# A two-block transformer kernel on one core: three changes in the order and split of VectorE and TensorE work

## The edit

Three edits. At the start, the first half of the low part of the fourth slot comes before the adds of the first squares and the second half after them; before, both came after. In the pooling stage, ScalarE and VectorE make the operand of the first pooled group after the split of slot 8 of the stage instead of slot 7. In the norm behind the feed-forward stage (`base == 12`), VectorE leaves the sums of y's squares in two tiles instead of adding them into one, and TensorE sums both with a matmul each.

```diff
--- before.py
+++ after.py
@@ -340,8 +340,9 @@
     split_lo(c, dve, 2)
     for q in range(6, PAIRS):
         low(q)
+    lo_part(c, dve, 3, 0)
     h_squares_dve(c, dve, st, 0, cols)
-    split_lo(c, dve, 3)
+    lo_part(c, dve, 3, 1)
 
 
 def begin_act(c, act, cols, g_pre):
@@ -533,8 +534,9 @@
 
 def y_sums_begin_pe(c, pe, t, base, cols, bank, a):
 
-    pe.wait_ge(c.sem("y_added"), Y_ADDED * (base // 4) + 4)
-    pe.matmul(c.ps[:, bank, a:a + cols.stop - cols.start], c.const("ones"), t["acc"][:, 0, cols], start=True, stop=False)
+    pe.wait_ge(c.sem("y_added"), Y_ADDED * (base // 4) + (3 if base == 12 else 4))
+    for j in range(2 if base == 12 else 1):
+        pe.matmul(c.ps[:, bank, a:a + cols.stop - cols.start], c.const("ones"), t["acc"][:, j, cols], start=j == 0, stop=False)
 
 
 def y_sums_end_pe(c, pe, t, base, cols, bank, a):
@@ -613,6 +615,8 @@
     dve.wait_ge(c.sem("y_added"), count + chunk)
     if chunk == 2:
         dve.tensor_tensor(t["acc"][:, 0:2, cols], t["acc"][:, 0:2, cols], t["acc"][:, 2:4, cols], ALU.add).then_inc(c.sem("y_added"), 1)
+        if base == 12:
+            return
         dve.wait_ge(c.sem("y_added"), count + 3)
         dve.tensor_tensor(t["acc"][:, 0, cols], t["acc"][:, 0, cols], t["acc"][:, 1, cols], ALU.add).then_inc(c.sem("y_added"), 1)
 
@@ -1037,7 +1041,7 @@
     y_stage_pe(c, pe, t, n0, c.xa, BOTH, 4, lambda s: pe.wait_ge(S("pooled_ready"), s + 1))
 
 
-MIXED_AT = {7: 0, 11: 1, 15: 2, 20: 3}
+MIXED_AT = {8: 0, 11: 1, 15: 2, 20: 3}
 
 
 POOL_FROM = [ROWS - SEQ - width for width in POOL_WINDOWS]
```

## The program it belongs to

```python
def rms_norm_2(x, g):
    xf = x.astype(jnp.float32)
    y = xf * lax.rsqrt(jnp.mean(xf * xf, axis=-1, keepdims=True) + NORM_EPS)
    return (y * g.astype(jnp.float32)).astype(x.dtype)

# first layer
hn = rms_norm(h, pre_norm_g[i])
y = diff_attention_mixer(hn, attn_w_in[j], attn_w_out[j], ...)
h = h + rms_norm(y, post_norm_g[i])

# pooling mixer: windows of 2, 4, 8, 16 rows, one for each group of 512 channels
pooled.append(s / cnt[None, :, None])
...
mixed = pooled - ug
mixed = jnp.einsum('blgc,gcd->blgd', mixed, w_group).reshape(B, L, D) * scale
return (mixed * jax.nn.silu(g)) @ w_out

# feed-forward, and its norm, the last but one of the kernel
f = (jax.nn.gelu(gate, approximate=True) * val) @ w_down[i]
h = h + rms_norm_2(f, post_ffn_norm[i])
e = p[i] @ w_ple[i]
h = h + rms_norm_2(jax.nn.sigmoid(h @ w_ple_gate[i]) * e, ple_norm[i])
```

## The kernel as it stood

| | before |
|---|---|
| median of 3 runs | 2520.42 us (2520.02 to 2521.41) |
| profiled execution | 2521.74 us, span 2520.2 us, granted clock 0.999 |
| TensorE busy (PE) | 2473.9 us, 98% |
| VectorE busy (DVE) | 1628.3 us, 65% |
| ScalarE busy (ACT) | 1181.4 us, 47% |
| GpSimd busy (POOL) | 131.7 us, 5% |
| waits of TensorE's products for low parts of weights (L199), whole span | 14.4 us in 14, longest 2.4 us |

### Its profile

The page is one execution under the profiler, slowest core; times in us unless marked ns, Lnnn a source line. Parts: engine busy times, 40 slices in busy tenths (PEclk is TensorE's granted clock), DMA queues, the critical chain, the costliest instruction groups (busy, mean ns, idle before and its releaser), DMA issues.

```text
span 2520.2 us, 51899 instructions
## 1 busy us (share of the span) xinstructions
PE 2473.9 (98%) x22306; PEld 2407.5 (96%) x22306; DVE 1628.3 (65%) x1923; ACT 1181.4 (47%) x1635; POOL 131.7 (5%) x77
## 2 busy tenths in 40 slices
PE   8999999999999989999999999999999999999999
PEld 8999999999999989889998999999999999999987
DVE  6666667657555688487476555486666666666684
ACT  5444455554434563352346334464443444444464
POOL 0000000003500012022000000000000000000000
PEclk9999999999999999999999999999999999999999
DMA  6444444344555453242243565545555555555543
GB/s 232 151 160 157 150 150 160 141 151 174 182 187 189 166 218 135 71 178 107 101 168 103 187 224 189 187 165 191 183 183 184 186 190 188 183 183 185 204 171 141
DMA packets 59097, 425.63 MB, mean 169 GB/s; under 512 B 6576, under 2 KB 6704, under 8 KB 8400
## 3 DMA queue, kind: packets, MB, share of 16 engines
q1 hardware_dynamic: 58464, 421.68, 46.6%
q0 software_dynamic: 496, 1.89, 0.3%
HBM read 419.21 MB, written 4.33 MB: 168 GB/s over the span
## 4 chain that ended last, share of the span: by engine, by line
PE 88%; DVE 8%; ACT 3%; issue 1%; POOL 1%; DMA 0%; DVEq 0%; SPq 0%; ACTq 0%; POOLq 0%
PE banks L236 25%; PE banks L238 24%; PE banks L237 24%; DVE weights_lo_sb L199 3%; PE banks L290 1%; PE banks L2239 1%; PE banks L2241 1%; PE banks L292 1%; PE banks L291 1%; PE banks L2240 1%; PE banks L1355 1%; ACT weights_hi_sb L185 1%; PE banks L670 1%; DVE xa_lo_sb L410 1%; PE banks L686 1%
## 5 line engine op out<-in xcount | busy, mean ns | idle before, releaser
L236 PE MATMUL banks<-xa_hi_sb,weights_hi_sb 128*128 128x256 f32 (+3 forms) x4325 | 1231.4, 285 | 30.1 <-DVE weights_lo_sb L199 14.1
L238 PE MATMUL banks<-xa_hi_sb,weights_lo_sb 128*128 128x256 f32 (+3 forms) x4325 | 1219.8, 282 | 0.0
L237 PE MATMUL banks<-xa_lo_sb,weights_hi_sb 128*128 128x256 f32 (+3 forms) x4325 | 1218.1, 282 | 0.0
L199 DVE TENSOR_TENSOR weights_lo_sb<-raw_weights_sb,weights_hi_sb 128x1024 fp32r<-128x1024 f32 x786 | 939.4, 1239 | 260.3 <-ACT weights_hi_sb L185 254.5
L185 ACT CAST weights_hi_sb<-raw_weights_sb 128x1024 fp32r<-128x1024 f32 x786 | 778.4, 1047 | 560.1 <-DMA raw_weights_sb<-weights 559.7
L236 PEld LDWEIGHTS banks<-xa_hi_sb,weights_hi_sb 128*128 128x128 f32 x4325 | 813.8, 188 | 38.1 <-issue 22.8
L237 PEld LDWEIGHTS banks<-xa_lo_sb,weights_hi_sb 128*128 128x128 f32 x4325 | 816.4, 189 | 0.2
L238 PEld LDWEIGHTS banks<-xa_hi_sb,weights_lo_sb 128*128 128x128 f32 x4325 | 814.9, 188 | 0.0
L236 PE MATMUL banks<-xb_hi_sb,weights_hi_sb 128*128 128x256 f32 (+1 forms) x688 | 196.9, 286 | 0.6 <-DVE o_sb L934 0.3
L238 PE MATMUL banks<-xb_hi_sb,weights_lo_sb 128*128 128x256 f32 (+1 forms) x688 | 195.0, 283 | 0.0
L237 PE MATMUL banks<-xb_lo_sb,weights_hi_sb 128*128 128x256 f32 (+1 forms) x688 | 194.9, 283 | 0.0
(11 more groups left out here) (446 smaller groups left out, 2351.3 us busy)
## 6 DMA issues: line engine op xcount, KB each, us to landing
raw_weights_sb<-weights SPq DMA_DIRECT2D x393, 1024.0 KB, 4.8
h_sb<-h SPq DMA_DIRECT2D x4, 544.0 KB, 8.3
h_aside<-h_sb SPq DMA_DIRECT2D x1, 2176.0 KB, 11.3
h_sb<-h_aside SPq DMA_DIRECT2D x1, 2176.0 KB, 11.0
out<-y_sb SPq DMA_DIRECT2D x4, 512.0 KB, 2.7
conv_gate_sb<-ple_gain POOLq DMA_DIRECT2D x1, 512.0 KB, 4.6
conv_value_sb<-ple_gain POOLq DMA_DIRECT2D x1, 512.0 KB, 7.5
masks_sb<-consts_rw POOLq DMA_DIRECT2D x1, 436.0 KB, 6.0
```

What stands on the lines that cost most here:

```text
L199: dve.tensor_tensor(c.w_lo[n % RAW][:, half], c.raw[n % RAW][:, half], c.w_hi[n % RAW][:, half].bitcast(F32), ALU.subtract).then_inc(c.sem ...
L236: pe.matmul(out, w_hi[:, k, a], x_hi[:, tile, cols], start=begin, stop=False)
L237: pe.matmul(out, w_hi[:, k, a], x_lo[:, tile, cols], start=False, stop=False)
L238: done = pe.matmul(out, w_lo[:, k, a], x_hi[:, tile, cols], start=False, stop=end)
```

## Forecast, written ahead of the run

The prediction took TensorE, busy 98% of the span, to bound the kernel. 2520.42 less 1.15 (fourth slot) and 1.89 (pooling stage), with 0 for the norm behind the feed-forward stage, gave 2517.4 us, range 2515.6 to 2519.8.

## Measured

Run time stayed within half a per cent, down by 0.18%.

| | before | after |
|---|---|---|
| median | 2521.64 us (20 runs) | 2517.43 us (20 runs) |
| lowest | 2519.62 us | 2516.34 us |
| ratio after to before | | 0.9982, 95% interval 0.9976 to 0.9988 |
| profiled execution, span | 2520.2 us | 2516.5 us |

The kernel is 4.2 us faster, with an interval of 3.0 to 6.1 us (the ratio's bounds times 2521.64). One of the 20 executions of after took 2994.72 us at a granted clock of 0.752; the ratio leaves it out.

A forecast was written before the change was run, and what follows sets the result against it.

The forecast's parts named there:

- a sum of 3.04 us: Whole kernel: 1.15 us at the fourth slot and 1.89 us in the pooling stage, taken off 2520.42 us.
- the two places that give the gain: Start and pooling stage: TensorE's waits for VectorE's low parts go, 1.15 us and 1.89 us.
- the third that gives none: Norm behind the feed-forward stage: VectorE drops an add of 0.42 us, TensorE's extra 0.70 us is hidden; net 0.
- The fourth slot: At the start: first half of the low part ready near 26.8 us, ahead of the adds, so TensorE gains 1.15 us.
- the whole 1.15 us: Fourth slot at the start: all of TensorE's idle time before 31.43 us counted as gain.
- The pooling stage: Operand one slot later: next slot's low part falls into VectorE's 8.24 us idle time if its load landed; gain 1.89 us.
- the way to the other side: Later low-part waits hang on loads or GpSimd, both gains are lost and the extra 0.70 shows: 2521.1 us; no separate chance.
- The norm behind the feed-forward stage: TensorE's second sum of 0.70 us hides in its 0.91 us wait for ScalarE's squares; net 0.
- the 0.70 of the prediction: Norm behind the feed-forward stage: time in us that TensorE's second sum was taken to need.
- The prediction's 92%: Whole kernel: chance 0.92 of a change within 0.2%, against 0.06 faster by more and 0.02 slower.

## Afterwards

### Why the prediction was right, and where its sum was short

The change made the kernel 4.2 us faster (median 2517.43 against 2521.64 us, ratio 0.9982, interval 0.9976 to 0.9988). The prediction had 2517.4 us, from a sum of 3.04 us taken off 2520.42, the median of three runs; over 20 runs the kernel before stands at 2521.64. So the absolute time was hit by luck in part, by two errors that cancel: the start was 1.2 us low, and the gain 1.2 us short. The direction, the two places that give the gain and the third that gives none were right. The main cause is that TensorE no longer waits for VectorE's low part at two places: the kernel with these two edits and without the third took 2517.70 us, 4.1 us less than the kernel before beside it. In the traces of both this kernel and the one with all three edits the norm behind the pooling stage is reached 3.84 and 3.83 us sooner (859.73 and 859.74 us, before 863.57), and that is nearly all of it.

**The fourth slot: the mechanism right, the term too small.** The prediction had the first half of the fourth slot's low part made ahead of the adds, so that TensorE's wait for it goes, and took the whole 1.15 us, the idle time that stands at TensorE's row. Measured from the first product to the sums of the first norm, the stretch went from 25.11 to 23.30 us with the full change and to 23.35 with this edit alone: 1.8 us. Two things were left out of the term.

First, an idle time in the row is not the gap. Matmuls overlap: the last product ahead of the wait began at 30.00 and is drawn 0.29 us long, but the next would have begun 0.12 behind it. It began at 31.43, so 1.43 - 0.12 = 1.31 us were lost, and the first product behind a wait takes longer as well (0.23 us from its start to the next), which makes about 1.4. The Trainium skill, "Perfetto Trace Analysis", section "Identifying the Most-Contended Engine", says that matmul busy time is no good measure of how near TensorE is to its peak, since pipelined instructions look smaller in a trace. The rows here, drawn 0.28 us long and 0.12 us apart, agree.

Second, the wait had been swallowing something else. At the start the products come 0.23 us apart and then 0.125 (rows of after around the change, timeline of TensorE):

```profile
12.81 0.42 PE L238 MATMUL banks<-xa_hi_sb,weights_lo_sb 128*128 128x272 f32 x1
13.04 0.32 PE L236 MATMUL banks<-xa_hi_sb,weights_hi_sb 128*128 128x272 f32 x1
13.20 0.29 PE L237 MATMUL banks<-xa_lo_sb,weights_hi_sb 128*128 128x272 f32 x1
```

The moment differs from execution to execution: 15.1 us in before, 13.2 in after, between 12.4 and 15.6 in the others. As long as VectorE's late half slot ended the wait, an early speed-up only made the wait longer: it was 1.15 us in before and 1.59 and 1.57 us in two kernels without this edit (one with the pooling edit alone, one with the second sum alone), and the stretch to the norm's sums was 25.11 us in all three. With the half slot early a late moment shows: 23.86 us where it came at 15.6, 23.30 to 23.35 where it came by 14.7. An earlier one gains no more, as TensorE then waits for VectorE's low part of its operand, 0.27 us in after and 0.60 us where the moment was 12.4 (timeline of TensorE, after):

```profile
17.64 0.36 PE L236 MATMUL banks<-xa_hi_sb,weights_hi_sb 128*128 128x272 f32 x1 [0.27 <-DVE xa_lo_sb L329]
```

So the edit is worth 1.25 to 1.8 us, and the single row of before showed its small end.

**The pooling stage: right, the term 0.1 to 0.2 short.** The prediction took TensorE's whole wait of 1.89 us for the low part behind the pooled operand, with VectorE's 8.24 us of idle time as the room in which that low part can be made first, if its load has landed (it had, at 593.00 us). The slot's low part went there, the wait is gone, and the stretch shrank from 829.04 to 826.94 us with all edits and 827.04 with this edit alone: 2.0 to 2.1 us. The overlap of matmuls explains it again: the gap between two starts was 609.76 - 607.59 = 2.17 us where 0.12 is usual. Nothing was given back. The prediction named the loads of later slots and GpSimd as the way to the other side. The low part of the second pooled group began at 625.72 us, in before at 628.80, so it came 3.1 us sooner. GpSimd did lose something on the first group: one of its operations became 0.84 us longer, in all four kernels with this edit (3.62 or 3.63 us) and in none of the four without it (2.78), while VectorE was splitting the extra slot. What makes it longer is not shown (timeline of GpSimd, before, then after):

```profile
600.87 2.78 POOL L1103 TENSOR_SCALAR sq_sb<-sums_sb 128x1024 f32<-128x1024 f32 x1
```

```profile
599.20 3.62 POOL L1107 TENSOR_SCALAR sq_sb<-sums_sb 128x1024 f32<-128x1024 f32 x1
```

It cost nothing, as VectorE still idled 4.27 us before the pooled operand came and TensorE did not wait.

**The norm behind the feed-forward stage: zero, as forecast.** The prediction hid the second sum in TensorE's wait for ScalarE's squares. It did lie there: the two sums ended 0.92 us before the squares came (0.91 before). They took 1.13 us where one took 0.70, so the second added 0.43 and not the 0.70 of the prediction, and the first began 2.04 us ahead of the squares' sums, in before 1.60. The stretch from the norm ahead of the feed-forward stage to the last matmuls took 859.71 us with the edit and 859.55 to 859.74 us without it, wherever the clock stayed up. The profile of after shows 1.6 us less in this stretch than that of before, but those belong to the clock, which had fallen to 0.50 in that one execution of before. That this edit keeps the clock up is not shown: the kernel with this edit alone gave a ratio of 0.9997 (0.9988 to 1.0006), and filling the same idle time with spare matmuls in the kernel before gave 1.0000 (0.9991 to 1.0009). In the single profiled execution of each kernel the clock fell there in three of the five without the second sum or spare matmuls and in none of the three with either, which is too few to tell.

**What the clock has to do with the rest.** The two removed waits make 3.8 us of the traces, the medians differ by 4.2, within an interval of 3.0 to 6.1. The granted clocks of the single executions allow an estimate of how the 4.2 divides. A fall lasts 3.4 us at half speed (see the end), which takes the mean over 2520 us to 0.999, so an execution that shows 1.000 holds none of full length. Of the 54 executions of the kernel before that were timed beside the experiments 5 show 1.000, with a median of 2520.29 us (2519.73 to 2520.89); of the 19 of after 9 do, with 2516.68 (2516.34 to 2516.97). Without falls the kernels thus lie some 3.6 us apart, and that is the worth of the removed waits. The other 0.6 us goes with falls that are rarer in after: the median of before stands 1.35 us above its executions without a fall, that of after 0.75.

**What stays open.** It is not shown which edit makes the falls rarer. Removing the pooling wait takes away one place: with spare matmuls in the last norm of the kernel before the clock fell right behind that wait, 1.84 us there, which cost 1.5 us. That was one execution. The second sum may do it as well: with it 14 of 30 executions show a granted clock of 1.000, and 10 of 85 without it or anything in its place. But spare matmuls in the same idle time, which should act the same way, gave 2 of 11, and the two other edits without the second sum had a median of 2517.70 us, 0.3 above that with it.

The prediction's 92% for a change within 0.2% was kept (0.18%), but the interval, 0.12 to 0.24%, reaches over that bound; a sum by gaps from start to start would have said 1.4 + 2.1 = 3.5 us, and closer to the bound.

### What to carry to other kernels

Take the gain of a removed wait of TensorE from the starts of the products on either side of it, less the usual spacing, and not from the idle time at the row: here 1.31 for 1.15 us and 2.05 for 1.89. A wait that ends at another engine's fixed time hides whatever speeds up or slows down ahead of it, so one profile gives one sample of its size; look at it in a second execution before it goes into a sum. Two profiles of kernels that differ by 0.2% can't be compared end to end: cut both at shared events, and set aside the stretches in which the granted clock differs.

### What the runs showed of the hardware

TensorE's granted clock fell from 1.00 to 0.50, 2.4 to 1.2 GHz, for some 3.4 us at a time (in before 0.79, 0.50 and 0.86 over three stretches of 2 us, which is 1.7 us of full clock lost). While the kernel had work left for TensorE, the falls in the eight traces began between 0.3 us before and 1.5 us behind its return from idle times of 1.5 to 2.5 us (in the last norm these are often two waits close together, 0.66 and 0.91 us in before). It did not fall every time: behind the same wait of 2.26 or 2.27 us near 907 to 911 us it fell in after, and not in before. The Trainium skill, "TensorE: Matmul & The Clock Gate", section "What's actually happening", says that a gate in front of the array halves its clock by how busy the engine has been; the falls here, all at idle time, agree.

A fall costs some 1.4 to 1.9 us, or nothing. Behind that wait the next one came 10.19 us later in after, and 8.63 in before (timeline of TensorE, before, then after):

```profile
910.74 0.39 PE L236 MATMUL banks<-xa_hi_sb,weights_hi_sb 128*128 128x256 f32 x1 [2.26 <-DVE weights_lo_sb L199]
...
919.37 0.35 PE L236 MATMUL banks<-xa_hi_sb,weights_hi_sb 128*128 128x256 f32 x1 [1.09 <-DVE weights_lo_sb L199]
```

```profile
906.91 0.39 PE L236 MATMUL banks<-xa_hi_sb,weights_hi_sb 128*128 128x256 f32 x1 [2.27 <-DVE weights_lo_sb L199]
...
917.10 0.36 PE L236 MATMUL banks<-xa_hi_sb,weights_hi_sb 128*128 128x256 f32 x1 [1.09 <-DVE weights_lo_sb L199]
```

The stretch from the norm ahead of the feed-forward stage to the last matmuls took 861.34 to 861.53 us in the three traces with a fall in it, and 859.55 to 859.74 in the other five. In after the clock fell behind a wait at 886 us, and the time to 894 us did not change, since the slower products ran into time in which TensorE of before had waited for VectorE's squares anyhow (timeline of TensorE, before, then after):

```profile
895.78 0.70 PE L493 MATMUL banks<-y_sb,consts_sb 128*128 128x256 f32 x2 [1.47 <-DVE y_sb L458]
896.92 0.39 PE L236 MATMUL banks<-xa_hi_sb,weights_hi_sb 128*128 128x256 f32 x1 [0.44 <-DVE weights_lo_sb L199]
```

```profile
891.95 0.70 PE L494 MATMUL banks<-y_sb,consts_sb 128*128 128x256 f32 x2
893.09 0.39 PE L236 MATMUL banks<-xa_hi_sb,weights_hi_sb 128*128 128x256 f32 x1 [0.44 <-DVE weights_lo_sb L199]
```

Both rows lie 3.83 us apart, like the events ahead of them, and the wait of 1.47 us is gone.

At the start the products came 0.23 us apart for 3 to 6 us and 0.125 behind that, though the granted clock's column says 1.00 for the whole time. The trace has no record of the clock before that moment: its first one stands at 15.0 us in before and at 13.1 in after. The spacing of the starts shows what the column does not.
